# A two-layer encoder trunk on 8 cores: order of the opening's bias split, warming transposes and first weight loads

## The edit

On ScalarE the rounding of the first half of the bias moves behind both halves of unit 0. On VectorE its four pieces are no longer written in a row ahead of the first weights: one each follows the low parts of units 0, 1, 2 and 3. On TensorE 10 warming transposes stand ahead of the transposes of the normed rows and 10 behind them, where 40 stood ahead; the 20 at the very start stay. On SyncE the second half of unit 0, and with it all that follows, waits until the own rows of x have landed. The load of the second half of the bias moves from ahead of unit 4 to ahead of unit 9, with its wait for `b_ready` at 4.

```diff
--- before.py
+++ after.py
@@ -102,6 +102,7 @@
 
 
 WARM_START = 40
+WARM_ROWS = 10
 G0_BANKS = (1, 3)
 WARM_NORM = 26
 WARM_KEYS = 8
@@ -395,6 +396,8 @@
                 if i == 0:
 
                     sp.dma_start(raw[0][:, 0:UNIT // 2], weights[0, :, 0:UNIT // 2]).then_inc(first_loaded, 16)
+
+                    sp.wait_ge(x_loaded["o"], 16)
                     sp.dma_start(raw[0][:, UNIT // 2:], weights[0, :, UNIT // 2:]).then_inc(loaded[0], 16)
                     return
                 sp.dma_start(raw[r][:, :], weights[i]).then_inc(loaded[r], 16)
@@ -418,7 +421,7 @@
             sp.dma_start(h_own[:, :], x_own).then_inc(x_loaded["o"], 16)
             sp.dma_start(h_halo[:, :], x_halo).then_inc(x_loaded["h"], 16)
             for i in range(UNITS):
-                if i == 4:
+                if i == 9:
 
                     sp.wait_ge(b_ready, N_V)
                     load_bias(sp, 1)
@@ -701,9 +704,10 @@
             pe.wait_ge(g_row_loaded, 16)
             for o, b in enumerate(G0_BANKS):
                 nc.tensor.matmul(ps[:, b, :], ones[:, :], g_pre[0:1, half_of(o)], start=True, stop=True).then_inc(g_spread, 1)
-            keep_warm(0, WARM_START)
+            keep_warm(0, WARM_ROWS)
             for t in ("o", "h"):
                 norm_transposes(0, t)
+            keep_warm(0, WARM_ROWS)
             first_slab()
             for s in range(1, N_V):
                 bank_free(s)
@@ -995,7 +999,6 @@
             load_bias(act, 0)
             square_h(0, "o")
             square_h(0, "h")
-            split_bias(0)
             act.wait_ge(first_loaded, 16)
             nc.scalar.activation(WH[0][:, 0:UNIT // 2], raw[0][:, 0:UNIT // 2], ACT.Copy).then_inc(first_hi, 1)
             for q in range(2):
@@ -1003,6 +1006,7 @@
             xt_hi(0, "h", 0)
             act.wait_ge(loaded[0], 16)
             nc.scalar.activation(WH[0][:, UNIT // 2:], raw[0][:, UNIT // 2:], ACT.Copy).then_inc(w_hi, 1)
+            split_bias(0)
             for i in range(1, NW):
                 hi(i)
             for c in range(N_V + N_U):
@@ -1292,8 +1296,6 @@
             nc.vector.memset(f(b_ones[B_ROWS, 0:P]), 1.0).then_inc(b_ones_set, 1)
             normed_0("o")
             normed_0("h")
-            for j in range(N_V):
-                split_bias(j)
             first, second = slice(0, UNIT // 2), slice(UNIT // 2, UNIT)
             dve.wait_ge(first_hi, 1)
             nc.vector.tensor_tensor(WL[0][:, first], raw[0][:, first], f(WH[0][:, first]), ALU.subtract).then_inc(first_lo, 1)
@@ -1302,8 +1304,10 @@
             xt_lo(0, "h", 0)
             dve.wait_ge(w_hi, 1)
             nc.vector.tensor_tensor(WL[0][:, second], raw[0][:, second], f(WH[0][:, second]), ALU.subtract).then_inc(w_lo, 1)
+            split_bias(0)
             for i in range(1, NW):
                 lo(i)
+                split_bias(i)
             for c in range(N_V):
                 lo(2 * c + NW)
                 add_halo_rows(c)
```

## What the kernel has to compute

```python
def rms_norm(x, g):
    y = xf * lax.rsqrt(jnp.mean(xf * xf, axis=-1, keepdims=True) + EPS)
    return (y * g.astype(jnp.float32)).astype(x.dtype)
...
hn = rms_norm(h, norm_mix_pre[layer])
mix = gmlp_mixer(hn, ...)
...
def gmlp_mixer(hn, w_in, b_in, ln_g, ln_b, w_s, b_s, w_out):
    z = jax.nn.gelu(hn @ w_in + b_in)        # 1024 -> 4096
    u, v = jnp.split(z, 2, axis=-1)
    v = layer_norm(v, ln_g, ln_b)
    ...                                      # mix v in blocks of 128 tokens
    gated = u * mixed.reshape(bsz, seq, GMLP_HALF)
    return gated @ w_out
```

## Where the time went without the edit

| What | Value |
|---|---|
| Median of 3 runs | 471.58 us (471.51 to 471.75) |
| Time of the profiled execution | 472.7 us |
| Span of its slowest core (core 3) | 470.8 us |
| Spans of the 8 cores | 466.1 to 470.8 us |
| Mean granted clock of TensorE by core | 0.989 to 0.999 |
| TensorE busy with matmuls, core 3 | 447.6 us (95% of the span) |
| VectorE, ScalarE busy, core 3 | 344.9 us (73%), 277.2 us (59%) |
| HBM traffic, core 3 | 112 MB, 238 GB/s over the span |

### One profiled run, no edit

How to read it: one execution, slowest core, us unless ns; L and a number is a source line. 1 busy time by engine, 2 the same in 40 slices (tenths; PEclk the granted TensorE clock), 3 DMA queues, 4 the chain that set the end, 5 groups by cost and what they waited for, 6 DMA issues and landing times.

```text
span 470.8 us, 5428 instructions; the slowest of 8 cores (466.1 to 470.8 us)
## 1 busy us (share of the span) xinstructions
PE 447.6 (95%) x2120; PEld 355.8 (76%) x2120; DVE 344.9 (73%) x339; ACT 277.2 (59%) x310; POOL 34.4 (7%) x54
## 2 busy tenths in 40 slices
PE   8699999999999999999999999988899999898994
PEld 7488886776888787888888888877567778676873
DVE  4866879876447869576767564569997898788775
ACT  3966565434326757656564634374677965777662
POOL 4004010000002330000000000121001000000000
PEclk9899999999999999999999999989999999999999
DMA  7999739856261399986646665422899499999971
GB/s 210 328 307 338 244 125 275 285 190 213 110 235 42 117 322 275 336 311 220 243 180 219 237 244 205 168 89 90 262 326 346 152 307 306 347 345 347 342 270 45
DMA packets 17516, 112.43 MB, mean 239 GB/s; under 512 B 2499, under 2 KB 2499, under 8 KB 4942
## 3 DMA queue, kind: packets, MB, share of 16 engines
q1 hardware_dynamic: 17474, 112.05, 70.1%
q10 hardware_dynamic: 16, 0.03, 0.0%
HBM read 111.55 MB, written 0.52 MB: 238 GB/s over the span
## 4 chain that ended last, share of the span: by engine, by line
PE 64%; DMA 14%; DVE 12%; ACT 5%; issue 2%; POOL 1%; DVEq 0%; ACTq 0%; POOLq 0%
PE ps L537 33%; PE ps L544 22%; DMA raw<-weights 12%; DVE WL L1166 7%; ACT WH L915 3%; DMA b_low<-b_below 2%; PE ps L666 1%; PE ps L667 1%; PE ps L652 1%; PE ps L665 1%; PE ps L654 1%; PE ps L637 1%; ACT prob L1115 1%; DVE b_sum L1243 1%; DVE XS L1197 1%
## 5 line engine op out<-in xcount | busy, mean ns | idle before, releaser
L1166 DVE TENSOR_TENSOR WL<-raw,WH 128x2048 fp32r<-128x2048 f32 x98 | 223.4, 2287 | 70.9 <-ACT WH L915 69.9
L915 ACT ACTIVATE WH<-raw 128x2048 fp32r<-128x2048 f32 x98 | 187.0, 1914 | 88.1 <-PE ps L537 54.0
L537 PE MATMUL ps<-WH,XS 128*128 128x512 f32 (+1 forms) x496 | 123.6, 390 | 4.2 <-ACT XS L958 2.9
L537 PEld LDWEIGHTS ps<-WH,XS 128*128 128x128 f32 x496 | 91.4, 188 | 23.5 <-ACT WH L1000 2.7
L537 PE MATMUL ps<-WL,XS 128*128 128x512 f32 (+1 forms) x248 | 66.1, 388 | 0.1
L537 PE MATMUL ps<-WH,HS 128*128 128x512 f32 x240 | 59.8, 391 | 0.1
L537 PEld LDWEIGHTS ps<-WL,XS 128*128 128x128 f32 x248 | 46.4, 189 | 9.9 <-DVE WL L1166 0.5
L537 PEld LDWEIGHTS ps<-WH,HS 128*128 128x128 f32 x240 | 44.7, 188 | 9.8 <-issue 0.5
L544 PE MATMUL ps<-WH,XS 128*128 128x512 f32 (+1 forms) x160 | 44.7, 403 | 0.5 <-DVE XS L1197 0.5
L544 PE MATMUL ps<-WL,XS 128*128 128x512 f32 (+1 forms) x160 | 43.2, 394 | 0.0
L544 PEld LDWEIGHTS ps<-WL,XS 128*128 128x128 f32 x160 | 30.6, 197 | 6.2 <-DVE WL L1166 0.2
(11 more groups left out here) (172 smaller groups left out, 410.9 us busy)
## 6 DMA issues: line engine op xcount, KB each, us to landing
raw<-weights SPq DMA_DIRECT2D x98, 1024.0 KB, 8.3
ln<-ln_gb SPq DMA_DIRECT2D x4, 512.0 KB, 12.5
g_post<-gains SPq DMA_DIRECT2D x4, 512.0 KB, 10.4
g_pre<-gains SPq DMA_DIRECT2D x3, 512.0 KB, 9.8
raw<-weights SPq DMA_DIRECT2D x2, 512.0 KB, 9.3
h_own<-x_own SPq DMA_DIRECT2D x1, 512.0 KB, 4.1
g_q<-gains SPq DMA_DIRECT2D x1, 512.0 KB, 11.6
y<-xn_own SPq DMA_DIRECT2D x2, 256.0 KB, 2.1
```

The lines of the kernel that those rows point to most:

```text
L537: mm = nc.tensor.matmul(dst, own_part(x, k, part), w[u % NW][:, slot * width:(slot + 1) * width], start=k == first, stop=k == last)
L915: nc.scalar.activation(WH[i % NW][:, :], raw[r][:, :], ACT.Copy).then_inc(w_hi, 1)
L1166: nc.vector.tensor_tensor(WL[i % NW][:, :], raw[RAW[i][0]][:, :], f(WH[i % NW][:, :]), ALU.subtract).then_inc(w_lo, 1)
```

## A guess before measuring

TensorE holds 64% of the chain, with the opening on the path: it gains 7.1 on core 3, the late second bias half caps this, the slowest core gains 4.6, so 471.6 becomes 467.0 us, range 464.7 to 470.0.

## Timing with the edit

Change in run time: -0.66%.

The changed kernel takes 468.63 us (median of 4 runs, 467.3 to 469.41), the kernel before 471.6 (471.51 to 471.75): a ratio of 0.9934, 95% interval 0.991 to 0.9958, 3.0 us faster. The forecast was 467.0, range 464.7 to 470.0. In 3 of 10 executions of the changed kernel, and in 2 of 49 of the kernel before beside the experiments, two cores or more ran at a lower mean granted clock and 8 to 22 us longer; the ratios leave such executions out, save that of load_at_11, which has no others.

The account below looks back on a forecast made before the run.

Parts of the forecast that it names:

- The opening, 7.1 on core 3: Start of the kernel: TensorE's first bias matmul comes at 17.1 instead of 24.2, 7.1 earlier.
- VectorE's list: Opening's path: halo norm until 10.5, low part at once until 11.7, three XS pieces until 13.5.
- rival 4: Opening: first weights land no earlier than 10.9, the opening gains 5.6, still 467.0; chance 0.44 together with the forecast.
- ten end at about 8.5, the x transposes follow at once: TensorE's opening: ten warming transposes, then x's, the halo's at 10.5, ten more by 12.3; nothing waits for those.
- Rival 2: TensorE's clock stays or falls low through the first slab; slowest core gains 1 to 3, 468.6 to 470.6; chance 0.20.
- main forecast: Whole kernel: 467.0, in a band of 466.3 to 468.5 with chance 0.44.
- the cap: At slab 4: the gain is at most 47.4 less the second bias half's landing time; core 3 keeps 4.9 of 7.1.
- The second bias half at 42.5: Its load, behind unit 8 in a full queue, lands at about 42.5 (bounds 41 to 44.5); ScalarE waits some 9.
- Rival 1: Second bias half isn't held up behind unit 8 and may land at 41; 464.4 to 466.5; chance 0.22.
- The closed chain: From ScalarE's rounding of the second bias half to VectorE's halo sum of slab 2: 10.25, before which slab 4 can't start.
- The sum of -4.6: Whole kernel: slowest core ends at 466.2 instead of 470.8; 4.6 off the median of 471.6 makes 467.0.
- Rival 3: Second bias half too late for slab 4: slower from a landing at 47.4 on, 473.7 at 49.5; slower has chance 0.05.

Follow-up runs that it names:

- load_at_11: The changed kernel with the second bias half's load ahead of unit 11 instead of unit 9; ratio 1.0464 to the kernel before, all executions with cores at a lower clock.
- again: The changed kernel timed once more, unaltered, beside other experiments; ratio 0.9945 to the kernel before.
- own_at_9: The changed kernel with own buffers and semaphore for the second bias half, no wait for the fourth piece, load still behind unit 8; ratio 0.9939 to the kernel before.
- bias_ahead: The changed kernel with the split of the first bias half back ahead of the first weights on ScalarE and VectorE; ratio 0.9978 to the kernel before.
- no_x_wait: The changed kernel without SyncE's wait for the own rows of x; ratio 0.9947 to the kernel before.
- warm_before: The changed kernel with the old warming, 40 transposes ahead of the rows of x and none behind; ratio 0.9954 to the kernel before.
- load_at_4: The changed kernel with the second bias half's load and its wait back ahead of unit 4; ratio 1.0086 to the kernel before.
- own_buffers: The changed kernel with own buffers and semaphore for the second bias half, loaded right behind unit 3 without a wait; ratio 0.9899 to the kernel before.
- own_no_warm: own_buffers without warming transposes ahead of or behind those of the normed rows, 0 and 0 instead of 10 and 10; ratio 0.9892 to the kernel before.
- own_ahead_0: own_buffers with no warming transposes ahead of those of the normed rows and ten behind; ratio 0.9908 to the kernel before.
- load_at_10: The changed kernel with the second bias half's load one unit later, ahead of unit 10; ratio 0.9999 to the kernel before.

## Review

### Why the prediction was right, and where its sizes were off

**The opening, 7.1 on core 3.** Right as to VectorE's list: low part at 10.4 for 10.5, XS done at 13.4 for 13.5, and b at 17.19 for 17.1 on core 5. The first half of unit 0 landed at 8.1 to 9.4 on seven of eight cores and 9.54 on core 0, so rival 4 is out in this profile; in again it landed as late as 10.9 and 11.5 on two cores. Wrong as to the cores: I took one late core of the profile before (core 2) and let the others end their ten transposes at 8.5. Five of eight reached b only at 19.3 to 20.4, core 3 among them: 3.8 earlier and not 7.1. The step that failed is "ten end at about 8.5, the x transposes follow at once". On cores 0, 1 and 3 TensorE's pace rose only at about 14. On cores 2 and 4 it had risen and fell again, so that the first products took 2.0 for 1.2. The kernel before had such a fall too, on six of eight cores between 15.3 and 23.4, so losing it is part of the gain elsewhere. Rival 2 thus came true in part, by both of its ways, and the measured 468.6 lies in its band (468.5 to 470.6) and not in that of the main forecast. Its price stayed small on these cores, as the cap left them little more: slab 4 could have come 1.2 to 1.5 earlier on cores 0, 1 and 3, and no earlier on 2 and 4.

**The second bias half at 42.5.** Right: the rounding starts at 42.0 to 43.6, about when unit 8 lands, after a wait of 5.8 to 9.2 on ScalarE. Rival 1 (it isn't held up) is out, by own_at_9 too: the load takes 11.9 to 16.0 from issue to landing. Yet the two don't land in order: on core 2 the bias landed at 43.6, and unit 8, issued 7.6 earlier, at 45.6; on core 7 it was the other way round by 1.2. The Trainium skill, "DMA: Bandwidth & Descriptors", section on queues, rings and completion order, says that completion is not first in, first out; the trace agrees on core 2, and the 2.0 there were no gain, since the whole queue was that much later.

**The closed chain.** Right to a tenth. On the 21 stalled cores of the first profile, of again and of own_at_9, slab 4's bias row stands 14.95 to 15.01 behind the start of the rounding; the forecast's chain of 10.25, and 4.7 from slab start to bias row, make 14.95. It sets slab 4 only where TensorE comes earlier than that: cores 1 and 3, which the forecast had under the cap, weren't, and neither was core 0.

**The sum of -4.6.** In the profiled executions the last core is 4.6 earlier at write 71 (373.3 to 368.7), the number of the forecast. That it is met so closely is partly luck. The forecast let core 1 decide, held by the cap to a gain of 3.0, and gave core 3 4.9; core 1 gained 3.7 and core 3 3.8 up to slab 4, both by their openings, without a stall, and the last at write 71 were core 5 before and cores 2 and 3 after. The medians differ by 3.0. The term that was mis-sized is the landing of the bias, taken as 42.5 and on core 1 as 44.2: in again the rounding starts at 43.5 to 46.0, the latest core (0) loses 2.4 by it and core 2, quick in the opening, 3.4, and write 71 is only 2.3 earlier than before. This rests on one profile of again; the executions behind the median of 468.63 have no other profile than the fast one. Taking the profiled difference off the median assumed that the profiled executions stand alike to their medians; before was 1.1 above, after 1.3 below.

**Rival 3.** Its mechanism is real and its point well placed: one unit later (rounding at 45.3 to 48.7) the ratio is 0.9999. `b_ready` reached 4 at 26.9 on core 7, where the text said 27, and at 26.1 to 29.6 over the cores, without the queue running dry.

**The parts.** The late places are what counts: the bias block off VectorE's path is worth roughly half of the gain or more (bias_ahead, 0.9978 for 0.9945). The wait for x and the shorter warming show nothing that the times can tell (no_x_wait, warm_before). Warming kept at 40 costs 3 on cores with the late pace, and spares the others the fall of the clock. The moved load is needed (load_at_4) and takes back some 2 of the gain (own_buffers, 0.9899 for 0.9945).

### What to carry to other kernels

A tiny load in a full queue is as late as the megabytes ahead of it: put it where its landing is due, in a buffer of its own, rather than behind what it would delay. When a load is moved back, look for the engine that waits for it in its own list, and follow the chain to the next wait that was nearly closed before; the cap it sets is the landing plus that chain. Where a single profile is the base, sum against it at a point ahead of noisy stages, and ask of each core which pace its opening had.

### What the runs showed of the hardware that was not expected

- The same opening work runs at two paces on the cores of one execution: the four gain matmuls take 1.98 on core 5 and 3.78 on core 3. The column of the granted clock is 1.00 in both, also at the start, where 20 transposes take 4.0 to 4.5 on every core. So in the first microseconds the pace has to be read from durations. The Trainium skill, "TensorE: Matmul & The Clock Gate", what's actually happening, has the lower level as the default that activity releases; that all cores begin at 0.23 for a transpose and end at 0.12 agrees with it.
- Waits of 0.4 and 0.65 on core 2 were followed by a granted clock of 0.50 for three microseconds; on core 5, with one of 0.65, it stayed at 1.00. On core 4 it fell at 9.6, ahead of TensorE's only wait there (0.34, at 11.4), and stayed at 0.50 until 16.4.
- The first four products behind the rows take 1.7 to 2.1 instead of 1.2 on no core with 40 transposes ahead (warm_before), on two and three with 10 and 10 (after, again), and on all eight with none ahead (own_no_warm, own_ahead_0).
- Waits of 3.1 to 5.2 on TensorE at 50 were followed, from about 60 to 220, by a granted clock near 0.8 on all eight cores of the profile of load_at_11, and waits of 2.0 to 3.6 by none in that of load_at_10.
